# Order of the high and low matrix products in the feed-forward gate and up projections

### What does this kernel compute?

```python
D_FF = 2816

def swiglu_ffn(h, w_in, w_out):
    g, u = jnp.split(h @ w_in, 2, axis=-1)
    return (jax.nn.silu(g) * u) @ w_out
```

### What was edited?

The 256-column products no longer follow the eight 512-column ones as one run. From the fifth chunk on, each 512-column product is followed by the 256-column product of four chunks before, and the last four 256-column products end the pass. The wait for `w_lo` moves from behind the eighth 512-column product to behind the fifth. The products, their number, the bank that they are summed in and the signal at the end of the pass stay.

```diff
+LAG = 4
...
-                    for k in range(KC):
-                        mm(bank[b][:, :], whi3[w][:, k, :], h_split[:, k * 512:(k + 1) * 512], k == 0, False, True)
-                    half_wait(q + i, turn * 6)
-                    for k in range(KC):
-                        ins = mm(half(b, 1), wlo3[w][:, k, :], hi3[:, k, :], False, k == KC - 1, True)
+                    for k in range(KC + LAG):
+                        if k < KC:
+                            mm(bank[b][:, :], whi3[w][:, k, :], h_split[:, k * 512:(k + 1) * 512], k == 0, False, True)
+                        if k == LAG:
+                            half_wait(q + i, turn * 6)
+                        if k >= LAG:
+                            ins = mm(half(b, 1), wlo3[w][:, k - LAG, :], hi3[:, k - LAG, :], False, k == KC + LAG - 1, True)
                     ins.then_inc(half_used, 1)
```

### What did one profiled run look like?

How to read it: one execution, slowest core, us unless ns; L and a number is a source line. 1 busy time by engine, 2 the same in 40 slices (tenths; PEclk the granted TensorE clock), 3 DMA queues, 4 the chain that set the end, 5 groups by cost and what they waited for, 6 DMA issues and landing times.

```text
span 2357.1 us, 44764 instructions
## 1 busy us (share of the span) xinstructions
PE 2296.6 (97%) x16568; PEld 2040.9 (87%) x16568; DVE 1750.5 (74%) x2782; ACT 1277.3 (54%) x1949; POOL 30.5 (1%) x71
## 2 busy tenths in 40 slices
PE   7999999999999999999999999999999999999998
PEld 7888988888888768888889998988888899989887
DVE  6898889887988777767667675766676676857666
ACT  5456464454445566446446573654464466646444
POOL 0000000000000000000000000000000000000000
PEclk9999999999999999999999999999999999999999
DMA  8897859977988315765555441555555554515553
GB/s 330 294 330 247 314 196 320 314 252 285 326 315 287 111 61 185 236 201 165 189 187 183 146 156 45 170 186 188 191 174 189 190 174 131 165 39 178 197 188 124
DMA packets 131445, 480.66 MB, mean 204 GB/s; under 512 B 14720, under 2 KB 14896, under 8 KB 130912
## 3 DMA queue, kind: packets, MB, share of 16 engines
q1 hardware_dynamic: 128448, 467.62, 58.4%
q0 software_dynamic: 2848, 10.93, 1.4%
HBM read 477.41 MB, written 1.07 MB: 203 GB/s over the span
## 4 chain that ended last, share of the span: by engine, by line
PE 85%; DVE 5%; ACT 4%; issue 3%; DMA 2%; SPq 0%; DVEq 0%; ACTq 0%; POOLq 0%; POOL 0%
PE bank L604 84%; DMA ring<-weights 2%; ACT work L1456 1%; ACT w_hi L1456 1%; PE bank L633 1%; DVE w_lo L2124 1%; DVE y L2158 1%; ACT h_split L1456 1%; DVE y L2314 1%; PE bank L1259 0%; DVE work L2557 0%; DVE x L2319 0%; ACT y L1456 0%; DVE x L2418 0%; PE bank L895 0%
## 5 line engine op out<-in xcount | busy, mean ns | idle before, releaser
L604 PE MATMUL bank<-h_split,w_hi 128*128 128x256 f32 (+1 forms) x5344 | 1148.9, 335 | 11.6 <-DVE h_split L2204 3.9
L2124 DVE TENSOR_TENSOR w_lo<-ring,w_hi 128x1024 fp32r<-128x1024 f32 x715 | 870.9, 1222 | 332.0 <-ACT w_hi L1456 330.7
L1456 ACT ACTIVATE w_hi<-ring 128x1024 fp32r<-128x1024 f32 x726 | 766.2, 1058 | 608.7 <-PE bank L604 506.1
L604 PEld LDWEIGHTS bank<-h_split,w_hi 128*128 128x128 f32 x5344 | 900.2, 191 | 102.2 <-issue 7.2
L604 PE MATMUL bank<-h_split,w_lo 128*128 128x256 f32 x3896 | 747.8, 283 | 0.5 <-DVE w_lo L2124 0.5
L604 PEld LDWEIGHTS bank<-h_split,w_lo 128*128 128x128 f32 x3896 | 612.1, 191 | 25.3 <-DVE w_lo L2124 0.9
L1456 ACT ACTIVATE work<-bank 128x512 f32<-128x512 f32 (+1 forms) x266 | 154.6, 586 | 323.2 <-PE bank L604 292.1
L604 PE MATMUL bank<-w_hi,act_hi 128*128 128x512 f32 x704 | 275.5, 391 | 0.2 <-DVE act_lo L2226 0.2
L604 PE MATMUL bank<-w_lo,act_hi 128*128 128x512 f32 x704 | 275.0, 391 | 0.0
L604 PE MATMUL bank<-w_hi,act_lo 128*128 128x512 f32 x704 | 274.0, 389 | 0.0
L2158 DVE CUSTOM_DVE_ANT_0 y<-ring,v_first 128x1024 f32<-128x1024 f32 x160 | 189.3, 1219 | 1.8 <-DMA ring<-weights 1.7
(11 more groups left out here) (227 smaller groups left out, 1558.7 us busy)
## 6 DMA issues: line engine op xcount, KB each, us to landing
ring<-weights SPq DMA_DIRECT2D x886, 512.0 KB, 4.9
work<-cmp POOLq DMA_DIRECT2D x8, 512.0 KB, 6.6
sq<-rows POOLq DMA_DIRECT2D x6, 512.0 KB, 7.3
work<-lora POOLq DMA_DIRECT2D x2, 1024.0 KB, 6.0
x<-x_in SPq DMA_DIRECT2D x1, 1024.0 KB, 5.7
out<-y SPq DMA_DIRECT2D x2, 512.0 KB, 2.6
const_sb<-consts POOLq DMA_DIRECT2D x1, 726.0 KB, 8.4
v_first<-c_in SPq DMA_DIRECT2D x1, 512.0 KB, 3.7
```

What stands on the lines that cost most here:

```text
L604: return nc.tensor.matmul(out, lhsT, rhs, start=start, stop=stop, skip_group_check=skip)
L1456: return nc.scalar.activation(out, in_, f, bias=bias, scale=scale, **kw)
L2124: tt(w_lo[q % SLOTS][:, :], ring[n % RING][:, c * HALF:(c + 1) * HALF], w_hi[q % SLOTS][:, :].bitcast(F32), ALU.subtract).then_inc(halves_ ...
```

### How long did it take before?

| what | value |
|---|---|
| time, median of 3 runs | 2358.95 us (2357.87 to 2361.35) |
| span of the profiled execution (its own time was not recorded apart) | 2357.1 us |
| TensorE busy | 2296.6 us, 97% of the span |
| VectorE busy | 1750.5 us, 74% |
| ScalarE busy | 1277.3 us, 54% |
| TensorE's share of the chain that ended last | 85% |
| mean granted clock of TensorE | 0.996 |

### What happened to the run time?

Change in run time: +0.35%.

The changed kernel takes 2366.66 us (median of 5 runs, 2362.80 to 2368.38) against 2358.01 us for the kernel before in the same comparison: a ratio of 1.0035, 95% interval 1.0024 to 1.0046. It is slower: by 8.7 us between the two medians, by 5.7 to 10.8 us by the interval. The granted clock was 0.997 in the profiled execution, 0.996 before, so the clock has no part in it.

A forecast was written before the change was run, and what follows sets the result against it. TensorE was taken as the bound; 918 more pairs add 0 to 3 us, the earlier wait nothing where read, with a possible 12 us gain otherwise. Forecast 2359.5 us, 8 times in 10 between 2349 and 2366; slower 0.2, within 0.2% 0.6.

The forecast's parts named there:

- TensorE bounds the kernel here: Whole kernel: TensorE is busy 97% of the span and hardly waits in the passes that the change touches.
- how soon one product starts behind another: No product is added or removed; gain only from sooner starts behind the other width, loss from the earlier wait.
- each weight load starts about as its predecessor product does: In a pass, loads lead their products by the predecessor's width: first short load 0.23 us, next long one 0.12 us.
- The other way that I gave: Short products behind long ones: 0.01 us of load wait hidden at 1224 of them, 12 us less, 2347 us; faster 0.2.
- A long and a short in turn then cost 0.23 + 0.12 us, as they do apart: Alternating products in a pass: turns cost 0 to 0.003 us a pair, 0 to 3 us in all.
- The count of 918 more pairs: The 2448 long products make 306 passes, each with three more turns of each kind.
- the earlier wait: w_lo is asked for 0.68 us sooner in a pass; in time in the row read, open where VectorE is fuller.

### Why was the prediction wrong?

The main cause of the measured 8.7 us (2366.66 us against 2358.01): a 512-column product takes longer when it stands behind a 256-column one in the part of the pass where the two now alternate. Its distance to the next start is 232, 241 or 236 ns there, against 227 ns in a steady run of long products, and the short products give back only 7, 2 and 0 of their 120 ns. That is 19 ns for the three extra pairs of a pass and, in the mean over the 302 passes that were read, 19.8 ns a pass: 6.0 us. Delays at waits for the low weight parts make up 1.7 us more in the two profiled executions. Together they are 7.7 of the 7.8 us by which the span grew.

Point by point:

- Right: TensorE bounds the kernel here, and the change acts on how soon one product starts behind another. Its busy time grew by 7.7 of the 7.8 us.
- Right: each weight load starts about as its predecessor product does, also in the changed order, so a long product had little to hide. The other way that I gave, 12 us gained because short products wait 10 ns for weights that a long product would hide, did not come: the steady 120 ns of a short product fell to 113 ns at one of the three added turns and to 118 at another, and the long products took back more than that.
- Wrong, and the step that failed: "A long and a short in turn then cost 0.23 + 0.12 us, as they do apart", priced at 0 to 0.003 us a pair, 0 to 3 us in all. The count of 918 more pairs held, but not the rule that a distance is set by the width of the product ahead alone, and the price was too small: 19.8 ns over three pairs is 0.0066 us a pair, and 918 of those are 6.1 us. Behind a run of long products the first pair takes 113 + 232 = 345 ns, less than the 347 ns apart; the second and third take 359 and 356 ns. I had taken the price from the turn that a pass of the old kernel already has, read in steps of 10 ns. To the nanosecond that turn costs 17 ns: 8 back at the first short products and 25 paid by the long ones behind them. At 17 ns a turn the 918 would have been put at 15.6 us, which is wrong as well: the price of a turn depends on the order around it.
- Overlooked: the old profile showed the stretch. Its eight long products last 1.98 us when they follow `down` steps and 2.00 us when they follow short products. By the nanosecond, the first five of a pass behind short products take 233, 236, 228, 232 and 231 ns in place of 227, 25 ns in all. I worked from a pass behind `down` steps alone, whose long products are not stretched, and so took the stretch for zero.
- Nearly right: the earlier wait. I priced it at nothing where a row of the trace showed `w_lo` in time, and left the rest open. In the changed kernel the idle time ahead of the short products is 1.6 us, 0.5 before. With the order of before kept and the wait moved alone, the kernel took 2359.53 us, a ratio of 1.0005 with an interval from 0.9996 to 1.0015. It is a side term, not the cause.
- The predicted 2359.5 us was 7 us low, and the upper bound of 2366 us lay 0.7 us under the measured 2366.66 us. The range leaned to the side of a gain, which the loads' start times already spoke against.

Four further kernels bear the cause out. With the short products one chunk behind in place of four, twice as many extra pairs, a pass behind `down` steps grew by 38 ns in place of 19 and the kernel took 2371.35 us; of the added pass time 8.8 us are distances between products and 3.7 us waits. (In passes behind another pass it grew by 28 ns in place of 19, so the loss is not simply in proportion to the pairs.) With the wait alone moved, nothing clear of the measurement was lost. With 512 columns in both kinds of product, and the order and the weight buffers as in the change, all sixteen distances of a pass were 227 ns, save behind 256-column products of another part, where the first five were 233, 236, 229, 232 and 231 ns; so it is the width, not the turn between buffers. With the short products summed into the other half of the bank the distances and the time (2366.39 us) stayed, so it is not which half of the bank was written last.

The Trainium skill, in TensorE: Matmul & The Clock Gate, section Back-to-back issue gap, gives columns / 2.4 + 2.5 ns for the isolated gap of warm products, which would be about 216 and 109 ns here whatever stands before, and holds that in a real stream this is too much at 512 columns, where it has about 131 ns. This trace differs from both: at a mean granted clock of 0.996 it has 227 and 120 ns in steady runs, and up to 241 ns behind a short product; the measurement decides. The same section says that in a real stream the spacing is set by weight loads and products together; no run here shows what part the loads have in it.

What stays open is why a long product is stretched. A load that starts only 110 to 117 ns ahead of its long product, in place of 223, is at hand as a reason. But in a pass behind short products the second to fifth long product are stretched as well, with loads that start 226 to 233 ns ahead. And with six extra pairs, in a pass behind another pass, the first long product behind a short one mostly takes only 224 ns, though its load starts 113 ns ahead. So a late load of its own weights does not explain it all, and no run took that apart.

### What carries over to other kernels?

Before putting products of two widths in turn on TensorE, compare the starts of the long products behind short ones with those in a run of their own, to the nanosecond and over many passes: a price of 6 to 7 ns a pair, less than the step of 10 ns in the rows, was 6 us of this kernel. Here both widths already ran back to back with the same small constant over their columns (227 - 2 x 107 = 13 ns, where 107 ns is what 256 columns more take, 227 - 120), and more turns only lost time. Fewer turns were not tried: the old kernel already pays 25 ns in each of 237 passes and 72 `down` steps that stand behind short products, an estimated 7.7 us. A mean taken from one kind of pass should be checked against the pass that follows another kind.

### What was not expected of the hardware?

The distances at a place depend on what ran before and repeat to about a nanosecond (in eight of ten passes of the changed kernel each lies within 1 ns). Behind a run of unstretched long products, long and short in turn go round in threes: 113 + 232, 118 + 241, 120 + 236 ns, and again. A run of short products settles at 120 ns only after one of 113 and one of 119, and the five long products behind it take 25 ns too long in all, in the kernel before as well.
